# Softmax attentions in six steps instead of eight, with weight copies, rotations and joints moved

**Profiler page.** One profiled execution on the slowest core, in us unless ns is written; L12 is line 12 of the kernel. 1 busy time (PEld: TensorE's weight loads), 2 busy tenths in 40 slices (PEclk: granted clock), 3 DMA queues, 4 the chain that ended last, 5 costly groups with the idle time before them and its releaser, 6 DMA issues.

```text
span 1056.1 us, 16654 instructions
## 1 busy us (share of the span) xinstructions
PE 1040.4 (99%) x5978; PEld 885.7 (84%) x5978; DVE 721.0 (68%) x1165; ACT 577.3 (55%) x871; POOL 1.0 (0%) x8
## 2 busy tenths in 40 slices
PE   9999999999999999999999999999999999999997
PEld 7999887787888888897777888888998778888886
DVE  6896769687766565677566856665678668665664
ACT  5654675673645445454556544544568666544541
POOL 0000000000000000000000000000000000000000
PEclk9999999999999999999999999999999999999999
DMA  8854445355565657555333756556354335565641
GB/s 291 287 179 162 144 135 198 124 197 179 176 203 185 195 196 226 173 180 181 119 120 113 242 187 194 186 189 193 128 182 145 135 120 192 189 216 188 192 139 40
DMA packets 53656, 185.34 MB, mean 175 GB/s; under 512 B 5968, under 2 KB 9184, under 8 KB 53600
## 3 DMA queue, kind: packets, MB, share of 16 engines
q1 hardware_dynamic: 52544, 183.51, 53.1%
q10 hardware_dynamic: 1056, 1.06, 0.3%
HBM read 183.48 MB, written 1.07 MB: 175 GB/s over the span
## 4 chain that ended last, share of the span: by engine, by line
PE 89%; DVE 5%; ACT 3%; issue 2%; DMA 0%; SPq 0%; DVEq 0%; ACTq 0%
PE ps L421 19%; PE ps L423 18%; PE ps L422 18%; PE ps L811 16%; PE ps L814 8%; PE ps L513 2%; DVE wlo L1550 2%; PE ps L591 1%; PE ps L615 1%; ACT whi L1099 1%; PE ps L787 1%; ACT arena L1160 1%; DVE arena L1620 1%; DMA raw<-stream 0%; PE ps L790 0%
## 5 line engine op out<-in xcount | busy, mean ns | idle before, releaser
L1550 DVE TENSOR_TENSOR wlo<-raw,whi 128x1024 fp32r<-128x1024 f32 x339 | 411.6, 1222 | 185.9 <-ACT whi L1099 182.8
L1099 ACT ACTIVATE whi<-raw 128x1024 fp32r<-128x1024 f32 x339 | 354.4, 1056 | 182.8 <-PE ps L423 122.7
L421 PE MATMUL ps<-whi,y_hi 128*128 128x512 f32 (+1 forms) x524 | 206.8, 395 | 0.5 <-DVE y_lo L1755 0.5
L423 PE MATMUL ps<-whi,y_lo 128*128 128x512 f32 (+1 forms) x524 | 203.6, 389 | 0.0
L422 PE MATMUL ps<-wlo,y_hi 128*128 128x512 f32 (+1 forms) x524 | 203.6, 389 | 0.0
L811 PE MATMUL ps<-hT,whi 128*128 128x512 f32 x720 | 179.8, 392 | 0.0
L811 PEld LDWEIGHTS ps<-hT,whi 128*128 128x128 f32 x720 | 130.6, 189 | 24.1
L421 PEld LDWEIGHTS ps<-whi,y_hi 128*128 128x128 f32 x524 | 98.5, 188 | 20.6 <-DVE y_lo L1755 1.4
L423 PEld LDWEIGHTS ps<-whi,y_lo 128*128 128x128 f32 x524 | 98.4, 188 | 20.7
L422 PEld LDWEIGHTS ps<-wlo,y_hi 128*128 128x128 f32 x524 | 98.6, 188 | 18.3
L814 PEld LDWEIGHTS ps<-hT,wlo 128*128 128x128 f32 x720 | 98.2, 190 | 7.0
(11 more groups left out here) (254 smaller groups left out, 1031.4 us busy)
## 6 DMA issues: line engine op xcount, KB each, us to landing
raw<-stream SPq DMA_DIRECT2D x339, 512.0 KB, 3.6
x<-x_in SPq DMA_DIRECT2D x2, 512.0 KB, 3.8
arena<-scratch ACTq DMA_DIRECT2D x1, 1024.0 KB, 12.0
arena<-rb SPq DMA_DIRECT2D x1, 1024.0 KB, 6.3
bm<-decay SPq DMA_DIRECT2D x1, 1024.0 KB, 6.0
out<-arena SPq DMA_DIRECT2D x4, 256.0 KB, 2.1
cst<-const SPq DMA_DIRECT2D x1, 906.0 KB, 9.2
arena<-gfin SPq DMA_DIRECT2D x1, 512.0 KB, 5.2
```

What stands on the lines that cost most here:

```text
L421: pe.matmul(o, a[0], b[0], start=start, stop=False)
L423: return pe.matmul(o, a[1], b[0], start=False, stop=stop)
L1099: act.activation(whi[:, u % RING, :], raw[:, u % RAW, :], ACT.Copy).then_inc(sem("hi_done"), 1)
L1550: dve.tensor_tensor(wlo[:, u % RING, :], raw[:, u % RAW, :], whi[:, u % RING, :].bitcast(F32), ALU.subtract).then_inc(sem("lo_done"), 1)
```

**Old kernel.**

| what | before |
|---|---|
| median of 3 runs | 1057.74 us (1057.65 to 1058.19) |
| profiled execution, its own time | 1057.88 us |
| its span | 1056.1 us |
| TensorE matmuls busy | 1040.4 us |
| TensorE weight loads busy | 885.7 us |
| VectorE busy | 721.0 us |
| ScalarE busy | 577.3 us |
| mean granted TensorE clock | 0.999 |

**Reference program.**

```python
# first layer, _dsa_attention: queries of a block against keys up to it
p = jax.nn.softmax(logits, axis=-1)
o = jnp.einsum('bqgnk,bqkgd->bqgnd', p, v_sel)
# second layer: fox_attention and chunked_relpos_attention
p = jax.nn.softmax(jnp.where(mask, s, -jnp.inf), axis=-1)
# third layer: mla_attention, its queries and keys with 64 + 32 features, 32 of them rotated
out = jnp.concatenate([x1 * cos - x2 * sin, x2 * cos + x1 * sin], axis=-1)
# every layer
x = x + mixer(rmsnorm(x, g))
x = x + jnp.square(jax.nn.relu(rmsnorm(x, g2) @ w_up)) @ w_down
```

**Patch.** An attention has 6 steps. Steps 0 and 3 take four heads of the first query block; steps 1, 2, 4 and 5 take two heads of the second. So the first three steps end one half of the output's features for all 256 tokens, and the output projection's parts are ordered by that half. The number of matmuls, transposes and exponentials stays. ScalarE copies the unit's high part ahead of the exponentials of a step. In the third layer the rotation runs for both token blocks in one set of instructions, the rotated key comes one unit before the queries, and the transposes of the queries are split in two. Where two units were done in halves at the start of a layer or of an MLP, there are three.

```diff
+        STEPS = 6
         def heads(a, n):
-            p = n % 4
-            return (p, p + 4) if a == 0 else (2 * p, 2 * p + 1)
+            h, i = divmod(n, 3)
+            t = min(i, 1)
+            pairs = (2 * h, 2 * h + 1) if i == 0 else (2 * h + i - 1,)
+            return t, [(p, j, p + 4 * j if a == 0 else 2 * p + j) for p in pairs for j in range(2)]
...
-        steps_a = {A_FROM + 3 * n // 2: n for n in range(10)}
+        steps_a = {A_FROM + 3 * n // 2: n for n in range(8)}
...
             def att_logits(a, n, q, k):
...
-                for j, h in enumerate(heads(a, n)):
-                    m = pe.matmul(ps[:, W0 + j, 0:w], q(h, t), k(h, w), start=True, stop=True)
+                for i, (p, j, h) in enumerate(hs):
+                    c = i // 2 * w
+                    m = pe.matmul(ps[:, W0 + j, c:c + w], q(h, t), k(h, w), start=True, stop=True)
...
-                for c in range(2 * (t + 1)):
+                for c in range(4):
                     m = tr(ps[:, W2, c * P:(c + 1) * P], Pb[:, n % 2, c * P:(c + 1) * P])
...
-                if n < 7:
+                if n < STEPS - 1:
                     att_logits(a, n + 1, q, k)
                 if n >= 2:
                     att_values(a, n - 2, v)
-                if 1 <= n < 9:
+                if 1 <= n <= STEPS:
                     att_turn(a, n - 1)
...
-                        for k in range(2):
+                        for k in range(3):
...
-                    first_two(1, seq[0:2])
-                if u >= 2:
+                    first_units(1, seq[0:3])
+                if u >= 3:
...
-                if n == 6:
+                if n == 5:
                     o_hi(a, 0)
-                if 0 <= n < 8:
-                    exps(n)
                 if n >= 2:
                     copy(n - 2)
+                if 0 <= n < STEPS:
+                    exps(n)
...
+                hi(u + LEAD)
                 if u in steps_a:
                     att_step(0, steps_a[u])
-                hi(u + LEAD)
```

More of the change, by code:

```diff
@@ L330, in model @@
         CONV_AT = (H_FROM + 2, H_FROM + 5, H_FROM + 8, H_FROM + 11)
-        steps_a = {A_FROM + 3 * n // 2: n for n in range(10)}
+        steps_a = {A_FROM + 3 * n // 2: n for n in range(8)}
         steps_a[A_FROM - 1] = -1
[L333 to L344, removed]
+        steps_ab = {(14 + n, 1): [(1, n)] for n in range(-1, 8)}
+        steps_ab.update({(23, 0): [(2, -1)], (23, 1): [(2, 0)], (24, 0): [(2, 1)]})
+        for n, at in enumerate(((25, 1), (26, 0), (26, 1), (27, 0), (27, 1), (28, 0))):
+            steps_ab[at] = [(2, n + 2)]
+        steps_cd = {(24 + (n + 1) // 2, (n + 1) % 2): [(3, n)] for n in range(-1, 8)}
         SB_SCORES = {8: 0, 11: 1, 14: 2, 17: 3}
@@ L580, in att_logits @@
             def att_logits(a, n, q, k):
[L581 to L585, removed]
+                t, hs = heads(a, n)
+                N = STEPS * a + n
+                if a == 2 and n in (0, 3):
+                    pe.wait_ge(sem("evac_v"), 4 + n // 3)
                 if N >= 1:
@@ L605, in att_values @@
             def att_values(a, n, v):
-                t, p = divmod(n, 4)
-                N = 8 * a + n
+                t, hs = heads(a, n)
+                N = STEPS * a + n
                 pe.wait_ge(sem("att_ptc"), N + 1)
-                if p == 0 and N >= 1:
-                    pe.wait_ge(sem("y_lo"), Y_DONE[a] + t)
+                if n in (0, 3) and N >= 1:
+                    pe.wait_ge(sem("y_lo"), Y_DONE[a] + n // 3)
                 for kt in range(t + 1):
-                    for j, h in enumerate(heads(a, n)):
-                        c = j * (t + 1) + kt
-                        m = pe.matmul(ps[64 * j:64 * j + 64, W3, p * P:(p + 1) * P], v(h, kt),
+                    for i, (p, j, h) in enumerate(hs):
+                        c = i * (t + 1) + kt
+                        at = p % 2 * S + t * P
+                        m = pe.matmul(ps[64 * j:64 * j + 64, W3, at:at + P], v(h, kt),
                                       PTb[:, n % 2, c * P:(c + 1) * P], start=kt == 0, stop=kt == t)
@@ L761, in _ @@
                 for k in range(4):
-                    if name == "wo0" and k % 2 == 0:
-                        pe.wait_ge(sem("mx_lo"), k + 2)
+                    if name == "wo0":
+                        pe.wait_ge(sem("mx_lo"), k + 1)
                     unit(name, k, lambda kt, t: (Y8[0][:, mixed_at(kt), t * P:(t + 1) * P],
@@ L774, in up_first @@
                 def up_first(u):
-                    b = pair_free((f"mlp{i}", 0))
+                    b = [pair_free((f"mlp{i}", 0))]
                     for kts in (range(0, KT // 2), range(KT // 2, KT)):
-                        for k in range(2):
+                        for k in range(3):
                             if kts.start == 0 and k == 1:
                                 turn_x(2 * i + 1, 1)
-                            o, slot = ps[:, b + k, :], (u + k) % RING
+                            if kts.start == 0 and k == 2:
+                                b.append(pair_free((f"mlp{i}", 1)))
+                            o, slot = ps[:, b[k // 2] + k % 2, :], (u + k) % RING
                             pe.wait_ge(sem("hi_done"), u + k + 1)
@@ L793, in up_first @@
                                 m.then_inc(sem("used"), 1)
+                    return b[1]
                 def up(g, u, r=0):
                     if g == 0:
-                        up_first(u)
-                    for k in range(2 if g == 0 else 0, 4):
+                        b = up_first(u)
+                    for k in range(3 if g == 0 else 0, 4):
                         half = 2 * g + k // 2
@@ L900, in out_job @@
                 pe.wait_ge(sem("y_lo"), Y_DONE[a] + 1)
-                for k in (4, 5, 6):
-                    out_part(name, k, 0)
-                    steps(plan, first + k, 0)
+                out_part(name, 4, 0)
+                steps(plan, first + 4, 0)
+                out_part(name, 4, 1)
+                out_part(name, 6, 0)
                 pe.wait_ge(sem("y_lo"), Y_DONE[a] + 2)
-                for k in (4, 5, 6):
-                    out_part(name, k, 1)
+                out_part(name, 5, 0)
+                out_part(name, 5, 1)
+                out_part(name, 6, 1)
                 turn_x(i, 0)
@@ L1022, in sb_values, with mla_turn @@
                         m.then_inc(sem("sb_v"), 1)
-            def mla_turn(src, c0):
-                for h4 in range(2):
+            def mla_turn(src, c0, parts=(0, 1)):
+                for h4 in parts:
                     if c0 >= 2:
@@ L1042, in _, with between @@
                 X = {"uq0": lat(0), "uq1": lat(0), "kn": lat(1), "vn": lat(1)}.get(name, h_all)
-                def turn_queries():
-                    pe.wait_ge(sem("sb_lo"), 2)
[L1047 to L1055, removed]
+                def between():
+                    if u == 3:
+                        spread_rs(2)
+                    if u == 23:
+                        mla_turn(qtk, 0, (1,))
+                if u == 0:
+                    first_units(2, seq[0:3])
+                if u >= 3:
+                    unit(name, k, X, between)
+                if u == 22:
+                    pe.wait_ge(sem("sb_lo"), 2)
+                    pe.wait_ge(sem("ro_q"), 1)
+                    mla_turn(qtk, 0, (0,))
                 if u in SB_SCORES:
                     if u == 8:
+                        pe.wait_ge(sem("evac_v"), evac_v_no["sk"] - 1)
+                    if u == 14:
                         pe.wait_ge(sem("evac_v"), evac_v_no["sk"])
@@ L1151, in exps @@
                 def exps(n):
-                    N = 8 * a + n
-                    w = P * (n // 4 + 1)
+                    N = STEPS * a + n
+                    t, hs = heads(a, n)
+                    w = P * (t + 1)
                     act.wait_ge(sem("att_nmx"), N + 1)
@@ L1157, in exps @@
                         act.wait_ge(sem("att_tr"), N - 1)
[L1158 to L1161, removed]
+                    for i in range(len(hs)):
+                        c = mx_at(n) + i
+                        m = act.activation(Pb[:, n % 2, i * w:(i + 1) * w], Lb[:, n % 2, i * w:(i + 1) * w], ACT.Exp,
+                                           bias=nmx[:, c:c + 1], accum_out=sums[:, c:c + 1])
                     m.then_inc(sem("att_exp"), 1)
                 def copy(n):
-                    N = 8 * a + n
-                    w = 2 * P * (n // 4 + 1)
+                    N = STEPS * a + n
                     act.wait_ge(sem("att_tr"), N + 1)
@@ L1169, in copy, with o_hi @@
                         act.wait_ge(sem("att_pv"), N - 1)
-                    act.activation(PTb[:, n % 2, 0:w], ps[:, W2, 0:w], ACT.Copy).then_inc(sem("att_ptc"), 1)
-                if n == 6:
+                    act.activation(PTb[:, n % 2, :], ps[:, W2, :], ACT.Copy).then_inc(sem("att_ptc"), 1)
+                if n == 5:
                     o_hi(a, 0)
-                if 0 <= n < 8:
```

(121 more changed lines are left out.)

41 lines of the change are left out of this document (22 added, 19 removed).

**Effect.** New time over old: 0.9866, so faster.

The changed kernel takes 1043.73 us (median of 4 runs, 1043.62 to 1045.07) against 1057.97 us for the kernel before in the same runs. The ratio is 0.9866, with a 95% interval of 0.9855 to 0.9878: 14.2 us or 1.3% faster. The forecast was 1053.6 us, 4.1 us less than the 1057.7 us it started from.

A forecast was written before the change was run, and what follows sets the result against it. TensorE was taken to bound the kernel, its matmuls busy for 1040.4 of 1056.1 us. From 1057.7 us, 4.1 of fixed cost and 1 of waits went off and 1 of new waits came on: about 1053.6 us, range 1050.8 to 1057.4.

The forecast's parts named there:

- Fixed cost of a step: Four attentions, two steps fewer in each: about 0.51 us of fixed TensorE time per step, 4.1 us saved in all.
- What the waits are worth: Values waiting for ScalarE's copy of transposed probabilities cost 1.9 us; half may go, 1 us, rotations and three-unit joints included.
- New waits of the bigger steps: At four-head steps, next logits wait for maxima behind four reductions and four exponentials in a row: 1 us added.
- The other side: Third layer, second layer's second attention: 1 us wait at each of 8 four-head steps, about 1061 us; slower by over 0.2%: 0.09.

**Why the prediction was wrong.**

The kernel went from 1058.0 to 1043.7 us, and 1053.6 us had been forecast, with a range from 1050.8 to 1057.4 us. The direction was right, and so was the saving of fixed cost. The size was not: 4.1 us forecast, 14.2 us measured, because the waits of TensorE were priced at almost nothing.

**The main cause.** About two thirds of the gain is waiting of TensorE that ended, some 9.6 us, and the rest is fixed cost. Counted between the first and the last weight matmul, the gain is 13.8 us. Its largest part is ScalarE's new order (the copy of the transposed probabilities and the weight copy ahead of the exponentials): with the old order put back in the changed kernel, 5.86 us came back; with the probabilities' copy alone put back behind the exponentials, 2.65 us, which by difference leaves 3.2 us to the weight copies. The six steps alone, put into the kernel before, gave 2.95 us. The two are not independent: taken out of the changed kernel the six steps cost 4.7 us, so the two together are worth 8.8 us, and how that divides depends on which comes first. Three-unit joints gave 2.58 us: with two units put back, that much came back, all of it at the five joints. The remaining 2.4 us were not undone by experiments and are assigned by place: 1.1 us where the first layer's mixed features are multiplied, and 1.3 us in the third layer, for the later latents and the rearranged rotations and queries. Every kernel that held these parts gained there, and the one with the six steps alone didn't. For the mixed features the traces point to TensorE now waiting for one part of them instead of two.

**Fixed cost of a step: right in its sum, partly by luck.** The prediction took 0.51 us for each step that goes, 4.1 us in all, as 0.21 us for the group of logits, 0.15 for the values and 0.15 for the transposes. In the first layer, where there are no other waits, the six steps alone saved 1.07 us for two steps, 0.53 us each, which makes 4.2 us for eight. Logits and values have the fixed cost that was read (four heads' logits take 0.65 us in one group and 0.84 in two; values 0.59 against 2 x 0.37 us). Transposes have none: by their starts, two take 0.19 us and four 0.41 us. The 0.37 us in the chain for two of them held the last one's modelled length. What was missing is the way in and out of the stream of weight products: the last product of a unit starts 0.32 instead of 0.23 us before the logits, and the first product after a step takes 0.20 instead of 0.12 us to the next. These 0.17 us happen to replace the 0.15 us that the transposes don't have.

**What the waits are worth: the step that failed.** The prediction gave 1 us to all waits that would go, with those at joints and rotations in it. They came to about 9.6 us (13.8 less 4.2 of fixed cost). It took one row of the list of TensorE's waits, 1.9 us for the copied probabilities, and halved it. The same list has 8.5 us in the whole program, of which 2.6 us are left after the change, and TensorE's idle time fell from 15.7 to 9.1 us, by 6.6 us. So most of the waiting that went could be seen as waiting, and was left out of the sum without a reason; that TensorE was busy for 99% was taken to mean that little could be gained there. The smaller part was booked as busy. TensorE's busy time fell by 7.5 us with the same 5978 matmuls; about 4.2 us of that are the fixed cost (in the first layer's attention all of the gain came out of busy time), which leaves an estimated 3.3 us of waits shorter than the modelled length of the matmul before them. The joints show these best: the three joints into an MLP stand in the list of waits with 0.3 us in all, and the third unit took 1.9 us out of them (0.59, 0.66 and 0.67 us by the starts), because the products there had waited for one pair of features after the other, 0.1 to 0.3 us each time, when a matmul is shown 0.40 us long. Another sign in the profile was the chain of waits, which ran for 10% of the span over VectorE, ScalarE and issue before, and for 2% after.

TensorE was busy for 99% of the span before and after, and the kernel still became 14.2 us shorter. The trace agrees with what the Trainium skill says in "Perfetto Trace Analysis", section "Identifying the Most-Contended Engine": that TensorE's busy share is not a good measure of how close it is to its limit.

**New waits of the bigger steps: taken for 1 us, not there in the changed kernel.** The largest wait for the maxima there is 0.2 us. With the six steps alone the bigger steps do bring waits, of another kind: values waited for the copied probabilities eight times, 4.1 us in all and at most 0.8 us, where it was four times and 1.9 us before, and the second layer gained only 0.48 and 0.63 us instead of 1.05 us an attention. With ScalarE's old order put back in the changed kernel, those two attentions gained just as little (0.45 and 0.59 us): the new order is what keeps the steps' full gain.

**The other side** (1 us of waiting at each of eight four-head steps of the third layer's attention and the second layer's second, 1061 us) didn't come about, as the largest wait of this kind is 0.2 us. Its count was also off: these two attentions have four such steps; eight is the number in all four attentions.

**What to carry to other kernels.**

When a change touches several stages, add up every row of waits in them and not one. For a TensorE that is busy for 99%, that list is a lower bound only (here 5.9 us of listed waits went and about 9.6 us by the starts), so look too at the distances between its starts in the stretch of the change, and at the share of the chain of waits that runs over other engines. When two engines serve a third in turns, put the copy that the third is waiting for ahead of the work that itself waits for the other engine. Here this was worth 5.86 us, but nothing in the first layer's attention, where TensorE wasn't waiting. Let each consumer wait for the part it needs and not for a pair. A change that makes steps bigger should be tried with the order of the serving engines, since here the bigger steps were worth 2.95 us with the old order and 4.7 us with the new.

**What the runs showed of the hardware.**

Four transposes of 128 columns cost a little over twice as much as two (0.41 and 0.19 us by their starts), while two groups merged into one saved 0.15 us (values, 2 x 0.37 against 0.59 us) and 0.19 us (logits, 0.84 against 0.65 us). Leaving a stream of weight products took 0.09 us more than going on in it (0.32 against 0.23 us), and coming back to it 0.08 us more (0.20 against 0.12 us).

The stretch before the first weight product took between 10.4 and 11.9 us in seven traces whose code there is the same. The difference is larger than the 1.1 us that some parts of this change are worth, so one execution can't tell such a part from none.
